# A third place for a pair's cached pages, and mask products behind all key products, in sparse decode attention

## What was changed

The pages of a pair get their place from a table, `SLOT`. Pairs 0 to 5 keep theirs. Pair 6 gets a third place, made of the region of `krT`, of `w_half` and of `kT`; its pages are loaded once all MLA scores are made and the prompt's projection is done. Pair 7 takes the place of pair 4. The DSA pairs' mask products come behind all five banks' key products, and the wait for the mask with them. `w_o` is loaded into place 0 when pair 5 is done, where it was loaded into place 1 when pair 6 was done; the weights `wqx`, `wkv` and the memory `memr` change sides with it.

```diff
@@ -149,13 +149,13 @@
         mbs = region(30152, NEWC // 2, p=NS).bitcast(BF16)
         PTs = region(31304, 2, SEQ)
 
-        w_o = region(8192, KD, D)
+        w_o = region(0, KD, D)
 
 
         w_half = [region(34440 + 512 * k, 512) for k in range(4)] + [kT[:, a, 0:SEQ] for a in range(4)]
-        wqx = region(0, KD, 256)
-        wkv = region(2048, KD, 512)
-        memr = region(6144, 2, D)
+        wqx = region(8192, KD, 256)
+        wkv = region(10240, KD, 512)
+        memr = region(14336, 2, D)
         mT = region(16384, KD, 256)
         mkv = region(18432, 2, 512)
         mkT = region(19456, 2, 256)
@@ -186,11 +186,26 @@
 
         ik_sp, ik_pool = sem("ik_sp"), sem("ik_pool")
         kr_in = [sem(f"kr_in{i}") for i in range(4)]
-        kv_sp = [sem(f"kv_sp{i}") for i in range(2)]
-        kv_pool = [sem(f"kv_pool{i}") for i in range(2)]
-        kv_act = [sem(f"kv_act{i}") for i in range(2)]
+        kv_sp = [sem(f"kv_sp{i}") for i in range(3)]
+        kv_pool = [sem(f"kv_pool{i}") for i in range(3)]
+        kv_act = [sem(f"kv_act{i}") for i in range(3)]
 
         SMP = [(kind, p) for kind in range(2) for p in range(NB // 2)]
+
+
+        SLOT = [1, 0, 1, 0, 1, 0, 2, 1]
+
+        def page(i, b2, j):
+
+            if SLOT[i] < 2:
+                return KV[:, SLOT[i], b2, j, :]
+            if b2 == 0:
+                return region(16384 + 256 * j, 256)
+            return region(34440 + 256 * j, 256) if j < 8 else kT[:, (j - 8) // 2, 256 * (j % 2):256 * (j % 2) + 256]
+
+        def user_before(i):
+
+            return next((u for u in range(i - 1, -1, -1) if SLOT[u] == SLOT[i]), None)
 
         IK_SP = 9
         PAGES = [(b2, 4 * c + a) for c in range(4) for b2 in range(2) for a in range(4)]
@@ -215,19 +230,31 @@
                 for j in range(j0, j1):
                     load_page(eng, ikT[64 * b2:64 * b2 + 64, p, j * PAGE:(j + 1) * PAGE], "ikT", b, j, done)
 
+        def loads_before(i, queue):
+
+            return 16 * sum(len(queue_pages(u, queue)) for u in range(i + 1) if SLOT[u] == SLOT[i])
+
+        def queue_pages(i, queue):
+            if SMP[i][0] == 0:
+                return PAGES if queue == "sp" else []
+            return {"sp": SP_PAGES, "pool": POOL_PAGES, "act": ACT_PAGES}[queue]
+
         def load_kv(eng, i, pages, done):
 
             kind, p = SMP[i]
+            user = user_before(i)
             if i == 0:
                 eng.wait_ge(S["at_oe"], n_self)
                 eng.wait_ge(S["out_st"], 16 * 4 * NBLK)
             elif i == 1:
                 eng.wait_ge(S["xi_mm"], 20)
+            elif SLOT[i] == 2:
+                eng.wait_ge(S["ss_S"], NB // 2)
+                eng.wait_ge(S["wo_mm"], len(WO))
             for n, (b2, j) in enumerate(pages):
-                if i >= 2 and (n == 0 or j // 4 != pages[n - 1][1] // 4):
-                    eng.wait_ge(S["ss_c"], 5 * (i - 2) + j // 4 + 1)
-                load_page(eng, KV[:, (i + 1) % 2, b2, j, :], ("poolM", "poolD")[kind], 2 * p + b2, j,
-                          done[(i + 1) % 2])
+                if user is not None and (n == 0 or j // 4 != pages[n - 1][1] // 4):
+                    eng.wait_ge(S["ss_c"], 5 * user + j // 4 + 1)
+                load_page(eng, page(i, b2, j), ("poolM", "poolD")[kind], 2 * p + b2, j, done[SLOT[i]])
 
 
 
@@ -303,7 +330,7 @@
                     sp.wait_ge(S["at_S"], n_self)
                     load_w_half(sp, 0)
 
-            sp.wait_ge(S["ss_c"], 5 * (NB - 1))
+            sp.wait_ge(S["ss_c"], 5 * (max(i for i in range(NB) if SLOT[i] == 0) + 1))
             sp.dma_start(w_o, T["w_o"]).then_inc(S["wo_in"], 16)
             sp.wait_ge(S["ss_c"], 5 * NB)
             sp.dma_start(memr, T["mem_prompt"][0].rearrange("(a p) d -> p a d", p=P)).then_inc(S["mem_in"], 16)
@@ -535,9 +562,11 @@
                     pr = P if c < 4 else NS
                     nc.scalar.activation(PTs[0:pr, k % 2, 0:n], bank(turn_bank(i, k), n, p1=pr), ACT.Copy)\
                         .then_inc(S["ss_PT"], 1)
-                    if c >= 1 and i + 2 >= NB // 2 and i + 2 < NB:
-
-                        load_kv(act, i + 2, [x for x in ACT_PAGES if x[1] // 4 == c - 1], kv_act)
+                    n = {2: 4, 3: 5, 4: 7}.get(i)
+                    if c >= 1 and n:
+                        load_kv(act, n, [x for x in ACT_PAGES if x[1] // 4 == c - 1], kv_act)
+                if i == 3:
+                    load_kv(act, 6, ACT_PAGES, kv_act)
                 if i == 1:
                     act.wait_ge(S["wo_mm"], 4)
                     load_w_half(act, 1)
@@ -1137,20 +1166,18 @@
 
             def pair_scores(i):
                 kind, p = SMP[i]
-                slot = (i + 1) % 2
-
-                pe.wait_ge(kv_sp[slot], 16 * (len(PAGES) * min(i // 2 + 1, 2) + len(SP_PAGES) * max(i // 2 - 1, 0)))
+                slot = SLOT[i]
+
+                pe.wait_ge(kv_sp[slot], loads_before(i, "sp"))
                 if kind == 0:
                     pe.wait_ge(kr_in[p], 16 * 2 * NPAGE)
                 else:
-                    pe.wait_ge(kv_pool[slot], 16 * len(POOL_PAGES) * (i // 2 - 1))
-                    pe.wait_ge(kv_act[slot], 16 * len(ACT_PAGES) * (i // 2 - 1))
+                    pe.wait_ge(kv_pool[slot], loads_before(i, "pool"))
+                    pe.wait_ge(kv_act[slot], loads_before(i, "act"))
                 if i >= 1:
                     pe.wait_ge(S["ss_exp"], i)
                 else:
                     pe.wait_ge(S["sw_done"], 2)
-                if kind == 1:
-                    pe.wait_ge(S["mbs_done"], 1)
 
 
                 for kc in range(5):
@@ -1163,7 +1190,7 @@
                             q = bdq[:, b, :, :, :].rearrange("p g n t -> p (g n t)")
                         for a in range(4 if kc < 4 else 1):
                             if kc < 4:
-                                k = KV[:, slot, b2, 4 * kc + a, 0:128]
+                                k = page(i, b2, 4 * kc + a)[:, 0:128]
                             else:
                                 k = kT[:, (0, 2)[kind], SEQ:NTOK]
                             o = bank(kc, k.shape[-1], a * PAGE, p0=64 * b2, p1=64 * b2 + 64)
@@ -1177,7 +1204,10 @@
                         if kc == 4:
                             last = M(bank(kc, n), same[:, 128 * p:128 * p + 128], cst[0:NS, C_NEW:C_NEW + NS],
                                      start=False, stop=True, skip_group_check=True)
-                    else:
+                if kind == 1:
+                    pe.wait_ge(S["mbs_done"], 1)
+                    for kc in range(5):
+                        n = 512 if kc < 4 else NS
                         last = M(bank(kc, n), same16[:, 2 * p:2 * p + 2, :].rearrange("p b c -> p (b c)"),
                                  mbs[:, kc * 512:kc * 512 + n], start=False, stop=True, skip_group_check=True)
                 last.then_inc(S["ss_S"], 1)
@@ -1206,7 +1236,7 @@
                     first = (c == 0)
                     if c < 4:
                         for a in range(4):
-                            v = KV[:, (i + 1) % 2, b2, 4 * c + a, 128:256]
+                            v = page(i, b2, 4 * c + a)[:, 128:256]
                             last = M(out, v, PTs[:, k % 2, a * P + 64 * b2:a * P + 64 * b2 + 64],
                                      start=(first and a == 0 and b2 == 0), stop=False, skip_group_check=True)
                     else:
```

## What the kernel has to compute

```python
ckv_all = jnp.concatenate([gather_pages(cache_mla_ckv[l], page_table), ckv_s], axis=1)
o_lat = mla_attend(q_lat, q_r, pos_s[None], ckv_all, kr_all)          # all 2048 + 8 keys
o_dsa = dsa_attend(dq, iq, iw, pos_s[None], ik_all, k_sample,         # best 256 keys by index score
                   functools.partial(gather_paged_rows, cache_dsa_kv[l], page_table, kv_s))
...
_, idx = lax.top_k(jnp.where(causal[None], score, -jnp.inf), topk)
s = jnp.einsum('btgnd,btkgd->btgnk', qg, kg).astype(jnp.float32) * DSA_HEAD_DIM ** -0.5
p = jax.nn.softmax(jnp.where(valid[:, :, None, None, :], s, -jnp.inf), axis=-1).astype(vg.dtype)
return jnp.einsum('btgnk,btkgd->btgnd', p, vg)
```

## The kernel as it stood

| | |
|---|---|
| profiled execution | 2482.96 us |
| its span | 2481.3 us |
| mean granted TensorE clock | 0.923 |
| PE busy | 2231.6 us (90%) |
| DVE busy | 1665.5 us (67%) |
| ACT busy | 881.3 us (36%) |
| POOL busy | 1038.8 us (42%) |
| samples' pairs of DSA | about 657 to 774 us of the span |
| granted clock, 657 to 676 us | 0.68 |
| granted clock, 750 to 775 us | 0.61 |

### Its profile

One profiled execution on the slowest core, in us unless ns is written; L12 is line 12 of the kernel. 1 busy time (PEld: TensorE's weight loads), 2 busy tenths in 40 slices (PEclk: granted clock), 3 DMA queues, 4 the chain that ended last, 5 costly groups with the idle time before them and its releaser, 6 DMA issues.

```text
span 2481.3 us, 37719 instructions
## 1 busy us (share of the span) xinstructions
PE 2231.6 (90%) x12806; PEld 1809.1 (73%) x12808; DVE 1665.5 (67%) x3370; ACT 881.3 (36%) x1407; POOL 1038.8 (42%) x968
## 2 busy tenths in 40 slices
PE   6988788888669897969999995999999999999998
PEld 3533454355456457969999995888888888888886
DVE  1334985489511235879789883588888888888875
ACT  2114233211122214335555553344443434333333
POOL 1001003441120002304777743777777777773221
PEclk9987679998777677989999998999999999999999
DMA  4000002544245006228888887589999999999983
GB/s 191 12 6 18 1 11 58 159 131 137 69 136 225 5 3 214 68 77 231 220 239 225 234 243 262 175 287 342 351 347 329 346 331 327 326 344 329 326 288 114
DMA packets 240120, 479.94 MB, mean 193 GB/s; under 512 B 49249, under 2 KB 141794, under 8 KB 238562
## 3 DMA queue, kind: packets, MB, share of 16 engines
q1 hardware_dynamic: 161666, 314.60, 37.7%
q0 software_dynamic: 71680, 144.69, 18.1%
q10 hardware_dynamic: 6624, 18.88, 2.2%
HBM read 436.26 MB, written 41.80 MB: 193 GB/s over the span
## 4 chain that ended last, share of the span: by engine, by line
PE 48%; DVE 4%; DMA 2%; ACT 1%; issue 0%; POOL 0%; SPq 0%; POOLq 0%; ACTq 0%; DVEq 0%
PE psC L2175 28%; PE psC L2192 19%; DMA rU<-in_peer_uT 2%; DVE Ul L2001 1%; PE psC L2163 1%; ACT Uh L1921 1%; DVE ohC L2017 0%; DVE gi L1351 0%; DMA gates<-gst 0%; DVE gv L1348 0%; DVE ohI L2014 0%; DVE wide L1432 0%; DVE cand L1355 0%; DVE wide L1414 0%; SPq L1809 0%
## 5 line engine op out<-in xcount | busy, mean ns | idle before, releaser
L2175 PE MATMUL psC<-xh,Uh 128*128 128x256 f32 (+1 forms) x2048 | 611.1, 298 | 44.7 <-DVE Ul L2001 42.9
L2175 PE MATMUL psC<-xl,Uh 128*128 128x256 f32 (+1 forms) x2048 | 605.1, 295 | 0.0
L2175 PE MATMUL psC<-xh,Ul 128*128 128x256 f32 (+1 forms) x2048 | 604.8, 295 | 0.0
L2175 PEld LDWEIGHTS psC<-xh,Uh 128*128 128x128 f32 x2048 | 386.8, 189 | 57.7 <-issue 25.4
L1870 POOL DMA_INDIRECT ring<-in_peer_v,idxV x256 | 293.3, 1146 | 248.0 <-DVE h L2058 133.4
L2175 PEld LDWEIGHTS psC<-xh,Ul 128*128 128x128 f32 x2048 | 387.3, 189 | 5.8
L2175 PEld LDWEIGHTS psC<-xl,Uh 128*128 128x128 f32 x2048 | 386.8, 189 | 0.0
L2001 DVE TENSOR_TENSOR Ul<-rU,Uh 128x1024 fp32r<-128x1024 f32 x256 | 312.1, 1220 | 88.4 <-ACT Uh L1921 87.2
L1878 POOL DMA_INDIRECT aS<-acts,idxA x256 | 314.9, 1230 | 78.1 <-issue 78.1
L2058 DVE SCALAR_TENSOR_TENSOR h<-ring,wS,h 128x1024 f32<-128x1024 f32 x256 | 327.5, 1286 | 9.3 <-DMA ring<-in_peer_v,idxV 8.9
L1921 ACT ACTIVATE Uh<-rU 128x1024 fp32r<-128x1024 f32 x256 | 269.9, 1054 | 118.7 <-DMA rU<-in_peer_uT 115.8
(11 more groups left out here) (287 smaller groups left out, 3400.7 us busy)
## 6 DMA issues: line engine op xcount, KB each, us to landing
rU<-in_peer_uT SPq DMA_DIRECT2D x256, 512.0 KB, 5.5
rV<-in_peer_v SPq DMA_DIRECT2D x128, 512.0 KB, 4.8
gr<-gates SPq DMA_DIRECT2D x32, 640.0 KB, 7.8
arena<-in_poolM SPq DMA_DIRECT2D x128, 128.0 KB, 2.1
acts<-stage SPq DMA_DIRECT2D x32, 512.0 KB, 5.3
gates<-gst ACTq DMA_DIRECT2D x6, 2048.0 KB, 8.7
wraw<-in_w_pq SPq DMA_DIRECT2D x16, 512.0 KB, 3.5
gates<-zeros SPq DMA_DIRECT2D x4, 2048.0 KB, 9.2
```

Of the source, the lines that this page charges most:

```text
L2175: last = M(bank(6 + k, hi - lo), a[:, at, c], x[:, d, lo:hi], start=(d == 0 and a is Uh and x is xh), stop=(d == KD - 1 and x is xl))
```

## Measured

New time over old: 0.9863, so faster.

The kernel after took 2450.15 us (median of four runs, 2449.70 to 2450.84) against 2483.99 us before; the ratio is 0.9863, with a 95% interval of 0.9851 to 0.9876. That is 33.8 us less. The profiled spans are 2448.2 us and 2481.3 us, 33.1 us apart. Everything but 0.3 us of it lies between the end of pair 3's last value product and the end of pair 7's, called the stretch from here on: 639.67 to 773.85 us before, 134.2 us, and 640.03 to 741.38 us after, 101.3 us.

A forecast was written before the change was run, and what follows sets the result against it. TensorE's queue, held up by the mask and twice by pages, was taken to bound the stretch: 8 + 17.4 + 4 = about 29 us, less 1 or 2 us for the exponential, giving 2456 us, between 2447 and 2466 us.

The forecast's parts named there:

- Pair 4's key products ahead of the mask: Pair 4's scores: key products end before the mask, five mask products of about 2 us follow; about 8 us off.
- The waits for pages: TensorE at two later pairs: waits of 17.4 us go entirely, less 1 or 2 us for waits on the exponential.
- some 40 us before they are wanted: Pages of pairs 6 and 7: both sets have some 40 us to load, so the waits of 17.4 us go.
- The clock: Key products after idle time ahead of pairs 6 and 7: some 2 us come back at each, 4 us together.
- The step that failed: Key products of a pair: the first sixteen take 2.85 us after a wait, where warm ones take 1.58 us.
- The way to the other side: Later stages: denser work lengthens a slow-clock stretch, 28 us given back, kernel ends at 2490 us; slower has chance 0.01.
- The earlier load of `w_o`: Load of w_o: worth nothing, as no wait for w_o is shown.

## Review

### Why the prediction was right in direction and range, and 6 us short

The forecast was 2456 us, between 2447 and 2466 us, and faster with a chance of 0.96. Measured were 2450.15 us: the main cause, three hold-ups of TensorE in the samples' DSA pairs, was read rightly, and between 5.6 and 7.0 us of the gain had another source that the forecast did not have.

**The main cause.** TensorE was held up once for the selection mask, with all of pair 4's products behind that wait, and twice for cached pages. The time from the end of pair 3 to the end of pair 7, called the stretch here, went from 134.2 us to 101.3 us, 32.8 of the 33.1 us by which the profiled spans differ: 13.8 us are idle time that went with the waits for pages, 8.5 us pair 4's scores, whose key products now run during the wait for the mask, and 8.6 us shorter scores of pairs 5 to 7. Moving the mask products and their wait alone made the stretch 15.4 us shorter (2467.9 us in all, with 2484.8 us for the kernel before beside it); the third place for pages alone made it 18.8 us shorter (2464.2 us).

**Pair 4's key products ahead of the mask: forecast 8 us, measured 8.5 us.** The end of pair 4's scores came 1.94 us after the mask and not 10.44 us. With the wait alone put back ahead of the key products the stretch was 6.1 us longer, and pair 4's scores ended 8.2 us after the mask: 6.3 us come from doing the key products during the wait, and the other 2.2 us from the new order of the products. VectorE, which sets the mask's time, was not slowed by the page loads that moved beside it: the mask came at 657.7 us, before at 657.5 us.

**The waits for pages: forecast 17.4 us less 1 or 2 us, measured 13.8 us.** They went, but pair 6 now waits 3.5 us for the exponential of pair 5, which the wait for pages of 9.0 us had hidden. The forecast named this wait and took it for half as long. It could be read from the kernel before:

```profile
684.92 0.15 DVE L825 TENSOR_SCALAR ssm<-ssm 128x1 f32<-128x1 f32 x1
...
693.88 1.40 ACTq L206 DMA_DIRECT2D arena<-in_poolD  x2
...
695.38 2.02 ACT L523 ACTIVATE arena<-psA,ssm 128x2112 f32<-128x2112 f32 x1 [1.93 <-issue]
```

Pair 5's scores ended at 682.4 us and its maximum was ready at 685.1 us, but in ScalarE's part of the program the exponential stands behind the copies for pair 4's turns and the page loads that it issues among them and after the last, and it began only at 695.4 us. So the banks come free some 15 us after the scores, and the turns and values of pair 4 take only 11.8 us of that. In the kernel after it is the same: page loads at 683.96 us, and the exponential at 685.46 us. Ahead of pair 7 in the kernel after, where ScalarE issues no loads among the copies before it, the wait is 0.13 us. What the wait of 3.5 us would be with these loads elsewhere was not tried.

The forecast also gave the pages of both pairs some 40 us before they are wanted. Pair 6's had that: GpSimd issued its share of them from 644.2 us on, and they were wanted at 687.7 us. Pair 7's had 28 us, from 677.4 to 705.0 us, and that was enough too.

**The clock: forecast 4 us, two at each pair; some 3 us came, nearly all of it at pair 7.** After the wait of 3.5 us ahead of pair 6 the granted clock was still only 0.77 over its scores, and its key products took 6.12 us where pair 7's took 4.63 us at 1.00. With the third place alone, and the order of the products as before, pair 6's scores fell by only 0.5 us, from 9.7 to 9.2 us, and pair 7's by 2.6 us, from 10.3 to 7.7 us. The Trainium skill, "TensorE: Matmul & The Clock Gate", section "Part 1: The HAM clock gate", says that the default state is throttled and that activity releases it; at pairs 6 and 7 the trace agrees. Behind them, over the last 20.7 us of the stretch, it does not: TensorE was busy for 18.4 us of them, and the granted clock was 0.52.

**The step that failed: the key products were costed at an unchanged rate.** The forecast priced a pair's warm key products at what they took with a mask product behind each bank, 1.58 us for a bank, and gave the new order nothing beyond the wait. (It calls a bank's 16 records sixteen products; they are eight. Its times are not touched by this.) But 34 key products in one row took 4.63 us, about 1.1 us for eight. With mask products put back between the banks for pairs 5, 6 and 7 alone the stretch was 7.0 us longer, 2.1 us for a pair at full clock. Counted from the other side, the third place alone left the stretch 14.0 us longer than the whole change did: 8.5 us of that are at pair 4, and the scores of the three pairs took 26.5 us in place of 20.9 us, 5.6 us more. Either is the main part of what the forecast lacks. With the products of the two output halves alternating, and the mask products still between, the stretch was only 2.1 us longer than after, in the trace of the fastest of four runs, and eight key products took 1.09 us: what had been lost was the overlap of products for the two halves of the output partitions. The Trainium skill, "TensorEngine Tiling (Array Packing)", section "Tiling Modes", says that different tiles can execute in parallel and that a change of tiling mode drains the TensorE. The runs agree with the first; what the change of mode costs by itself is small here, as the scores of a warm pair with eight more changes took 5.77 us against 5.55 us, by estimate about 0.03 us each.

**A small term nobody counted.** The turns and values of pair 5 took 10.1 us in place of 11.4 us. In the kernel before ScalarE issued page loads of pair 7 among its copies of that pair; now it issues them among those of pair 4, and pair 6's at the end of pair 3. The turns and values of pair 6, with no loads among them in either kernel, took 10.1 us in both. That this is the reason was read from the two programs and traces and not tried alone.

**What the sum is.** 8.5 for pair 4, 13.8 for the waits, 8.6 for the scores of pairs 5 to 7 (order and clock together) and 1.7 for turns and values make 32.6 us of the stretch's 32.8 us. The forecast's 28 us had 8, 16 and 4. So what the stretch gained beyond the forecast, 4.8 us, is a difference of misses in both directions: the waits and the clock gave some 3 us less than forecast, and the order of the products, the turns and pair 4 some 8 us more. The other 1 us of the 6 us lies outside the stretch.

**The way to the other side did not come about.** The fear was a longer stretch at half the clock. In the kernel after the last turns and values, 720.7 to 741.4 us, ran at a granted clock of 0.52, as they had before at 0.55, and took the same time: from the end of pair 7's scores to the end of the stretch it is 30.81 us in both. The earlier load of `w_o` was forecast to be worth nothing; neither trace has a wait for it, and it was not tried alone.

### What to carry to other kernels

When a wait hides another, price the removal up to the next one: here 17.4 us of waits for pages gave 13.8 us, because the exponential was due 3.5 us after the point to which they could shrink. A product that depends on a slow producer belongs behind all the work that doesn't, and this pays twice if the moved product had kept narrower products from running side by side. Where products write half of the output partitions, let the two halves alternate: between full-width products eight of them took 1.09 us so and 1.58 us four by four. In one long row, without full-width products between, four by four was as good here.

### What the runs showed of the hardware

- Key products of 128 rows by 64 columns overlap when neighbours write different halves: eight of them, four and four between full-width products, took 1.58 us, and alternating 1.09 us, at full clock. Whether it is the products or the loads of their weights that gain by it, these runs do not separate.
- A full-width product between them costs little by itself: by estimate about 0.03 us for each change, once the halves alternate (5.77 against 5.55 us for a pair's scores with eight more changes).
- The granted clock stayed at its lower level through a stretch in which TensorE was nearly always busy. Two stretches of the kernel after show the same kinds of work, the turns and values of pairs 6 and 7 (us from the start, length, then busy time of PE, PEld, DVE, ACT and POOL with the number of instructions, granted clock, DMA share, GB/s):

```profile
710.50:720.70 10.20, 9.95 (x87) 9.43 (x85) 2.51 (x2) 4.55 (x7) 0.00 (x0) 1.00 0.51 220
720.70:741.40 20.70, 18.36 (x85) 17.82 (x85) 0.64 (x5) 4.71 (x6) 0.00 (x0) 0.52 0.00 1
```

The second begins with a wait of 2.33 us, and took twice as long. Eight value products (sixteen records) took 3.5 us there and 1.9 us in the first. All runs of this study have it in the same place. With either half of the change alone the eight records of transposes right behind the wait still took 1.09 us, and the value products behind them 3.68 and 3.67 us: there the clock fell after TensorE had begun to work again. Why a wait of 2.33 us is followed by 20 us at the lower level, and one of 3.5 us by only a few, stays open.
